# Delta pairs on raw q and k, their sums of squares on four column groups, and low parts of weight units in two operations

### What is the reference?

```python
def l2norm(x):
    xf = x.astype(jnp.float32)
    return xf * lax.rsqrt(jnp.sum(xf * xf, axis=-1, keepdims=True) + EPS)

qkv = jax.nn.silu(causal_dwconv(jnp.concatenate([dq, dk_, dv_], axis=-1), dn_conv_w[l]))
cq, ck, cv = jnp.split(qkv, [DN_QK, 2 * DN_QK], axis=-1)
cq = l2norm(cq.reshape(B, T, DN_HEADS, DN_DK))
ck = l2norm(ck.reshape(B, T, DN_HEADS, DN_DK))
...
do = gated_delta_chunkwise(cq, ck, cv, g, beta)
do = do * lax.rsqrt(jnp.mean(do * do, axis=-1, keepdims=True) + EPS) * dn_norm_g[l]

def gated_delta_chunkwise(q, k, v, g, beta):
    ...
    qc = to_chunks(q) * (dk ** -0.5)
    ...
    k_beta = kc * bc[..., None]
    A = jnp.where(strict, jnp.einsum('bhnid,bhnjd->bhnij', k_beta, kc) * L, 0.0)
    rhs = jnp.concatenate([vc * bc[..., None], k_beta * jnp.exp(G)[..., None]], axis=-1)
    sol = lax.linalg.triangular_solve(eye + A, rhs, left_side=True, lower=True, unit_diagonal=True)
    u, w = sol[..., :dv], sol[..., dv:]
    attn = jnp.where(causal, jnp.einsum('bhnid,bhnjd->bhnij', qc, kc) * L, 0.0)
    q_dec = qc * jnp.exp(G)[..., None]
    k_dec = kc * jnp.exp(G[..., -1:] - G)[..., None]
    chunk_dec = jnp.exp(G[..., -1])

    def step(S, inp):
        u_n, w_n, q_n, k_n, a_n, d_n = inp
        v_new = u_n - jnp.einsum('bhcd,bhdv->bhcv', w_n, S)
        o = jnp.einsum('bhcd,bhdv->bhcv', q_n, S) + jnp.einsum('bhij,bhjv->bhiv', a_n, v_new)
        S = S * d_n[..., None, None] + jnp.einsum('bhcd,bhcv->bhdv', k_n, v_new)
        return S, o
```

### Which lines change?

q and k are no longer normalised. After the silu, only k is transposed (16 fewer transposes of tiles there, and none back); the squares of q and k are summed over partitions by four matmuls with a stationary block of 128 x 32 ones, each into its own 32 partitions of one PSUM bank, that is, on its own quarter of TensorE's columns. Their result is copied, transposed in four tiles, and gives 16 numbers for each token of a chunk. The norm of k goes into factors of the rows (`rate`, `krate`, `rk`), the norm of q into the epsilon of the last norm (`obias`). The start of the inverse (`start_block`) stands ahead of the convolution of v, which stands in front of the levels for pairs 0 to 2, and in steps within the levels for pair 3. The scaling of k moves from GpSimd to VectorE. In every stage the subtraction for `wl` is done in pieces of 1024 columns.

```diff
     def lo_unit(pool, u, slot, size=2048):
         pool.wait_ge(w_hi, u + 1)
-        nc.gpsimd.tensor_tensor(wl[:, slot, 0:size], raw[:, slot, 0:size], wh[:, slot, 0:size].bitcast(F32),
-                                ALU.subtract).then_inc(w_lo, 1)
+        for c in range(0, size, 1024):
+            part = slice(c, c + 1024)
+            ins = nc.gpsimd.tensor_tensor(wl[:, slot, part], raw[:, slot, part], wh[:, slot, part].bitcast(F32), ALU.subtract)
+        ins.then_inc(w_lo, 1)
...
     POINTS = {
-        "pe": "qkT qT2 Grow kk At at vT u o oT".split(),
-        "act": "silA sq2 sd cinB cvq eR eE AT aT silB Uex uev osq osd ohi".split(),
-        "dve": "cvA ss qn eD A attn cvB T0 vb oss on oy olo".split(),
+        "pe": "kT sT Grow kk At at vT u o oT".split(),
+        "act": "silA sq cin dz eR eE rk AT aT silB Uex uev osq osd ohi".split(),
+        "dve": "cvA ssr wk eD A attn T0 cvB vb oss on oy olo".split(),
     }
...  delta_pe
-            panel_b(pe, u + 3, 4, 5)
+            panel_b(pe, u + 3, 4, 6)
             await_point(pe, "act", pp, "silA")
-            for a in range(4):
+            for e in range(2):
                 for c in range(NT):
-                    ins = pe.transpose(tile_of(PS, a, c), tile_of(cv, a, c), ident[:, :])
+                    pe.transpose(tile_of(PS, 2 + e, c), tile_of(cv, 2 + e, c), ident[:, :])
+            await_point(pe, "act", pp, "sq")
+            for g in range(4):
+                ins = mm(PS[32 * g:32 * g + 32, 0, :], ones[:, 0:32], work[:, 512 * g:512 * (g + 1)], start=True, stop=True)
             at_point(ins, "pe")
-            panel_b(pe, u + 3, 5, KD)
-            await_point(pe, "dve", pp, "qn")
-            for a, src in ((0, wE), (2, wkd)):
-                for e in range(2):
-                    for c in range(NT):
-                        ins = pe.transpose(tile_of(PS, a + e, c), tile_of(src, e, c), ident[:, :])
+            panel_b(pe, u + 3, 6, 7)
+            await_point(pe, "dve", pp, "ssr")
+            for c in range(NT):
+                ins = pe.transpose(PS[:, 1, c * P:(c + 1) * P], sums[:, c * P:(c + 1) * P], ident[:, :])
             at_point(ins, "pe")
-
-            await_point(pe, "act", pp, "cinB")
+            panel_b(pe, u + 3, 7, KD)
+            await_point(pe, "dve", pp, "wk")
+            for e in range(2):
+                for c in range(NT):
+                    mm(tile_of(PS, e, c), tile_of(cv, e, c), tile_of(cv, 2 + e, c), start=True, stop=True)
+            await_point(pe, "act", pp, "cin")
...
-            await_point(pe, "act", pp, "silB")
-            for e in range(2):
-                for c in range(NT):
-                    ins = pe.transpose(tile_of(PS, 6 + e, c), tile_of(cv, 4 + e, c), ident[:, :])
-            at_point(ins, "pe")
             if pp < 3:
+                turn_v(pe, pp, 6)
                 pe.wait_ge(fl_ev, GATES + q - KD + 2)
                 wide_mm(pe, q + 3, 3, 0, KD)
...
-            if pp == 3:
-                next_panel(pe, pp, 6)
             await_point(pe, "dve", pp, "T0")
...   in each level
-                next_panel(pe, pp, 2 if pp < 3 else 1)
+                next_panel(pe, pp, 1)
...   the products of the level
+                next_panel(pe, pp, 1)
...
+    def turn_v(pe, pp, bank):
+        await_point(pe, "act", pp, "silB")
+        for e in range(2):
+            for c in range(NT):
+                ins = pe.transpose(tile_of(PS, bank + e, c), tile_of(cv, 4 + e, c), ident[:, :])
+        at_point(ins, "pe")
...  delta_act
-            await_point(act, "pe", pp, "qkT")
-            act.activation(wE, PS[:, 0:2, :], ACT.Square)
-            at_point(act.activation(wX, PS[:, 2:4, :], ACT.Square), "act")
+            await_point(act, "act", pp, "silA")
+            at_point(act.activation(work[:, 0:2048], cv[:, 0:4, :], ACT.Square), "act")
             rounds(act, u + 4, 1)
-            await_point(act, "dve", pp, "ss")
-            at_point(act.activation(ssq, ssq, ACT.Sqrt), "act")
             act.wait_ge(w_used, u + 4)
-            act.activation(dz[:, 2 * pp:2 * pp + 2, :], PS[:, 6:8, :], ACT.Silu)
             at_point(act.activation(cin, PS[:, 4:6, :], ACT.Copy), "act")
-            await_point(act, "pe", pp, "qT2")
-            at_point(act.activation(cv[:, 0:4, :], PS[:, 0:4, :], ACT.Copy), "act")
+            at_point(act.activation(dz[:, 2 * pp:2 * pp + 2, :], PS[:, 6:8, :], ACT.Silu), "act")
...  delta_dve
-            await_point(dve, "act", pp, "sq2")
-            dve.tensor_reduce(ssq[:, 0:8], chunks(wE), AX.X, ALU.add)
-            dve_link(dve.tensor_reduce(ssq[:, 8:16], chunks(wX), AX.X, ALU.add))
-            at_point(dve.tensor_scalar(ssq, ssq, EPS, None, ALU.add), "dve")
-            await_point(dve, "act", pp, "sd")
-            dve_link(dve.reciprocal(ssq, ssq))
...
+            await_point(dve, "pe", pp, "kT")
+            at_point(dve.tensor_copy(sums, PS[:, 0, :]), "dve")
+            await_point(dve, "pe", pp, "sT")
+            dve_link(dve.tensor_scalar(ssq.rearrange("p (g c) -> p g c", g=4),
+                                       PS[:, 1, :].rearrange("p (c g s) -> p g c s", g=4, s=32)[:, :, :, 0], EPS, None, ALU.add))
+            dve_link(dve.reciprocal(rk2, ssq[:, 8:16]))
...   rate, krate and obias, on 128 x 8 elements each
+            tt(chunks(wkd[:, :, :]), chunks(PS[:, 2:4, :]), per_head(kdf, pp), ALU.mult)
+            at_point(tt(chunks(wkb[:, :, :]), chunks(PS[:, 2:4, :]), krate3.unsqueeze(3).to_broadcast([P, 2, NT, P]), ALU.mult),
+                     "dve")
...
             start_block(Tc, wU, level[1])
+            dve_link(tt(tiles(wE), tiles(wE), everywhere(seen), ALU.mult))
+            at_point(tt(wE, PS[:, 0:2, :], wE, ALU.mult), "dve")
             await_point(dve, "act", pp, "AT")
             at_point(start_block(Uc, wAT[:, :, :], level1T), "dve")
...
+            v_taps = conv_taps(dve, pp, 4, 6, cin)
+            if pp < 3:
+                for tap in v_taps:
+                    tap()
+                scaled_v(dve, pp, 6)
...   in each level
+                if pp == 3 and l < 4:
+                    v_taps[l]()
```

More of the change, by code:

```diff
@@ L10 @@
+import functools
 import itertools
@@ L1876, in two_blocks_kernel @@
     wE, wX, wT, wU = (work[:, 1024 * j:1024 * (j + 1)].rearrange("p (e t) -> p e t", e=2) for j in range(4))
-    cin = work[:, 2048:3072].rearrange("p (a b) -> p a b", a=2)
-    ssq = rstat[:, 0:16]
+    cin = wvb[:, :, :]
+    sums = work[:, 0:512]
+    ssq, rk2, rk = rstat[:, 0:16], rstat[:, 16:24], rstat[:, 24:32]
+    rate, krate, obias, oss = (rstat[:, 32 + 8 * j:40 + 8 * j] for j in range(4))
     Sst = place(86 * KB + 384, "Sst", [P, 2, P])
     POINTS = {
-        "pe": "qkT qT2 Grow kk At at vT u o oT".split(),
-        "act": "silA sq2 sd cinB cvq eR eE AT aT silB Uex uev osq osd ohi".split(),
-        "dve": "cvA ss qn eD A attn cvB T0 vb oss on oy olo".split(),
+        "pe": "kT sT Grow kk At at vT u o oT".split(),
+        "act": "silA sq cin dz eR eE rk AT aT silB Uex uev osq osd ohi".split(),
+        "dve": "cvA ssr wk eD A attn T0 cvB vb oss on oy olo".split(),
     }
@@ L1987, in delta_pe @@
             at_point(ins, "pe")
-            await_point(pe, "act", pp, "cvq")
+            await_point(pe, "act", pp, "dz")
             for e in range(2):
                 for c in range(NT):
-                    k = tile_of(cv, 2 + e, c)
-                    mm(tile_of(PS, 6 + e, c), k, k, start=True, stop=True)
-                    ins = mm(tile_of(PS, e, c), tile_of(cv, e, c), k, start=True, stop=True)
+                    kt = tile_of(cv, 2 + e, c)
+                    ins = mm(tile_of(PS, 6 + e, c), kt, kt, start=True, stop=True)
             at_point(ins, "pe")
             wide_mm(pe, q, 2, 0, KD)
-            for j, who, bank, src in ((1, "A", 4, wU), (2, "attn", 0, wX)):
+            for j, who, bank, src in ((1, "A", 4, wU), (2, "attn", 0, wE)):
                 await_point(pe, "dve", pp, who)
@@ L2055, in delta_pe @@
                 ins.then_inc(d_TU, 1)
-            next_panel(pe, pp, 2 if pp < 3 else 1)
+            if pp == 3:
+                turn_v(pe, pp, 4)
+            next_panel(pe, pp, 2)
             await_point(pe, "act", pp, "Uex")
+            await_point(pe, "dve", pp, "vb")
             pe.wait_ge(d_Um, 2 * ROUNDS * (pp + 1))
-            pe.wait_ge(d_scaled, 3 * (pp + 1))
+            pe.wait_ge(d_scaled, pp + 1)
             for e in range(2):
@@ L2124, in delta_pool @@
             u = ud + 6 * pp
[L2125 to L2129, removed]
+            los(pool, u + 4, 2)
             await_point(pool, "act", pp, "eR")
@@ L2132, in delta_pool @@
             pool.tensor_tensor(cv[:, 0:2, :], cv[:, 0:2, :], wX, ALU.mult).then_inc(d_scaled, 1)
-            los(pool, u + 5, 5 if pp < 3 else 4)
+            los(pool, u + 6, 4 if pp < 3 else 3)
     def delta_act(act):
@@ L2157, in delta_act @@
             at_point(act.activation(wE, wE, ACT.Exp, scale=-1.0), "act")
```

(61 more changed lines are left out.)

### Where does the old version spend its time?

How to read it: one execution, slowest core, us unless ns; L and a number is a source line. 1 busy time by engine, 2 the same in 40 slices (tenths; PEclk the granted TensorE clock), 3 DMA queues, 4 the chain that set the end, 5 groups by cost and what they waited for, 6 DMA issues and landing times.

```text
span 2405.5 us, 30144 instructions
## 1 busy us (share of the span) xinstructions
PE 2290.5 (95%) x12186; PEld 1841.5 (77%) x12186; DVE 1090.0 (45%) x1502; ACT 857.2 (36%) x860; POOL 875.6 (36%) x394
## 2 busy tenths in 40 slices
PE   7999999989999999999999999999999999999997
PEld 5888887766656778888877778778887777788786
DVE  6422104656754362220180632655465546877602
ACT  4322213347544342222233632333424244333312
POOL 3444443333312434435443243323223233343343
PEclk9999999999999999999999999999999999999998
DMA  4332323344322323322322122212121133323221
GB/s 134 97 100 92 88 96 93 79 53 66 95 76 79 116 84 98 98 86 95 97 88 79 36 79 88 89 48 76 53 71 53 52 134 94 99 88 94 71 95 71
DMA packets 162137, 203.36 MB, mean 85 GB/s; under 512 B 12204, under 2 KB 116983, under 8 KB 162039
## 3 DMA queue, kind: packets, MB, share of 16 engines
q1 hardware_dynamic: 155264, 197.16, 27.3%
q10 hardware_dynamic: 6775, 4.80, 0.7%
HBM read 191.45 MB, written 10.49 MB: 84 GB/s over the span
## 4 chain that ended last, share of the span: by engine, by line
PE 67%; DVE 19%; ACT 6%; issue 5%; POOL 1%; DMA 0%; DVEq 0%; ACTq 0%; SPq 0%; POOLq 0%
PE PS L209 18%; PE PS L211 17%; PE PS L210 17%; DVE work L591 2%; ACT wh L191 1%; POOL wl L200 1%; PE PS L236 1%; PE PS L237 1%; DVE cv L2200 1%; PE PS L238 1%; DVE h_lo L352 1%; DVE xT L683 1%; DVE work L587 1%; DVE work L596 1%; PE PS L1079 1%
## 5 line engine op out<-in xcount | busy, mean ns | idle before, releaser
L200 POOL TENSOR_TENSOR wl<-raw,wh 128x2048 fp32r<-128x2048 f32 (+1 forms) x214 | 790.2, 3693 | 1380.6 <-ACT wh L191 1380.5
L209 PE MATMUL PS<-h_hi,wh 128*128 128x512 f32 x1696 | 677.6, 400 | 14.1 <-POOL wl L200 4.0
L211 PE MATMUL PS<-h_hi,wl 128*128 128x512 f32 x1696 | 663.2, 391 | 0.0
L210 PE MATMUL PS<-h_lo,wh 128*128 128x512 f32 x1696 | 663.0, 391 | 0.0
L191 ACT ACTIVATE wh<-raw 128x2048 fp32r<-128x2048 f32 (+1 forms) x214 | 333.1, 1557 | 778.0 <-PE PS L211 715.0
L209 PEld LDWEIGHTS PS<-h_hi,wh 128*128 128x128 f32 x1696 | 319.9, 189 | 93.5 <-issue 10.0
L211 PEld LDWEIGHTS PS<-h_hi,wl 128*128 128x128 f32 x1696 | 319.7, 189 | 68.5
L210 PEld LDWEIGHTS PS<-h_lo,wh 128*128 128x128 f32 x1696 | 320.2, 189 | 63.1 <-issue 1.0
L209 PE MATMUL PS<-act_hi,wh 128*128 (+1 forms) x528 | 209.5, 397 | 4.8 <-POOL wl L200 1.8
L211 PE MATMUL PS<-act_hi,wl 128*128 (+1 forms) x528 | 209.3, 396 | 0.0
L210 PE MATMUL PS<-act_lo,wh 128*128 (+1 forms) x528 | 209.3, 396 | 0.0
(11 more groups left out here) (451 smaller groups left out, 2998.7 us busy)
## 6 DMA issues: line engine op xcount, KB each, us to landing
raw<-in_w_in_dram SPq DMA_DIRECT2D x96, 512.0 KB, 4.7
raw<-in_w_up_dram SPq DMA_DIRECT2D x82, 512.0 KB, 4.8
raw<-in_w_down_dram SPq DMA_DIRECT2D x132, 256.0 KB, 2.8
raw<-in_w_gate_dram SPq DMA_DIRECT2D x42, 512.0 KB, 4.0
raw<-in_w_in_dram SPq DMA_DIRECT2D x16, 256.0 KB, 3.6
raw<-in_w_out_dram SPq DMA_DIRECT2D x16, 256.0 KB, 2.8
raw<-in_w_ret_br_dram SPq DMA_DIRECT2D x8, 512.0 KB, 4.5
gates<-stage SPq DMA_DIRECT2D x16, 256.0 KB, 5.4
```

What stands on the lines that cost most here:

```text
L200: nc.gpsimd.tensor_tensor(wl[:, slot, 0:size], raw[:, slot, 0:size], wh[:, slot, 0:size].bitcast(F32), ALU.subtract).then_inc(w_lo, 1)
L209: nc.tensor.matmul(dst, sh, mh, start=start, stop=False)
L210: nc.tensor.matmul(dst, sh, ml, start=False, stop=False)
L211: return nc.tensor.matmul(dst, sl, mh, start=False, stop=stop)
```

### How long did it take before?

| | |
|---|---|
| median of 3 runs | 2406.43 us |
| the profiled execution, its own time | 2407.61 us |
| its span | 2405.5 us |
| TensorE busy | 2290.5 us, 95% of the span |
| VectorE, ScalarE, GpSimd busy | 1090.0, 857.2, 875.6 us |
| mean granted TensorE clock, share of full speed | 0.983 |
| the four delta pairs | about 1480 to 1950 us of the span |
| TensorE busy from 1490 to 1600 us | 105.21 of 110 us |
| TensorE busy from 1600 to 1710 us | 104.12 of 110 us |
| subtraction that gives `wl` of a unit of 2048 columns, GpSimd | median over all its forms 4.562 us |

### What happened to the run time?

The kernel needs nearly the same time, 0.48% less.

The changed kernel took 2395.86 us (median of 15 runs, 2390.55 to 2400.87); the kernel before took 2408.21 us in as many runs beside it (2401.68 to 2413.2). The ratio is 0.9952 with a 95% interval of 0.9944 to 0.996: 0.5% faster, some 12 us. The profiled execution has a span of 2391.7 us where that of before had 2405.5 us.

What follows compares the result with a forecast made beforehand. TensorE, busy for 95% of the span, was taken as the bound. Waits for q and k (10 us), silu and v (5), minus new v waits (4), plus TensorE work (2) made 13 us less: 2393 us, range 2382 to 2404.

Steps and rivals of the forecast that it cites:

- the split elsewhere: zero: Outside the delta pairs: cutting the low-part subtraction means shorter blocks for VectorE and a slightly later low part; zero gain.
- what the new order of the pairs costs: Delta pairs 0 to 2: v's convolution ends later than the filler ahead of its transposes; 1.5 us each, 4 us in all.
- the 1 us a pair that was left to it: Delta pairs, wait for normalised q and k, 13.9 us in four: 1 us a pair stays, about 10 us go.
- the waits for silu (2.7 us) and for v in the last pair (3.5 us): Delta pairs: these two TensorE waits should mostly go, about 5 us.
- groups that run together: Delta pairs, four float32 products of 512 columns: 0.9 us if column groups run together; the favourable bound, 1.6 us less a pair.
- groups in turn: Delta pairs, the same four products: 3.6 us if column groups do not run together; the other bound, 1.1 us more a pair.
- the figure of the forecast: TensorE's own work in the delta pairs, after transposes removed and added and the four products: 2 us less in all.
- The strongest way to the other side: Column groups in turn, v's convolution making TensorE wait 4 us a pair, late split subtractions: about 2414 us; slower had 0.08.
- late low parts: Every stage, within the slower case: split subtractions reach TensorE late; no separate size given.

### Why was the prediction right in its number and wrong in its reason?

**The measured outcome.** The kernel went from 2408.21 to 2395.86 us because GpSimd's subtraction for the low part of weights was cut in two, so that VectorE, some of whose instructions cannot run beside it, is held for half as long: one addition on 16 numbers took 4.10 us before and 1.89 us with the cut. With this cut alone the kernel took 2396.44 us (2407.72 us before, ratio 0.9951); with the new delta pairs alone it took 2407.75 us (ratio 1.0004). The forecast of 2393 us with a range of 2382 to 2404 us holds the time, but the whole gain had been placed in the delta pairs, and there mostly in their new form. That the sum came out is luck: the cut gave 11.3 us where nothing had been put, and the new pairs gave nothing where 13 us had been put.

**The step that failed first: "the split elsewhere: zero".** The forecast had put the cut at nothing outside the delta pairs: shorter blocks for VectorE, a slightly later low part. It was known from the profile that one addition on 16 numbers took 4.10 us because GpSimd's 4.60 us operation was running. The forecast used this inside the delta pairs only. But the same GpSimd operation is done for every weight unit, all through the kernel, and where a late VectorE is what TensorE waits for, it counted. With the cut alone TensorE's wait in retention fell from 6.6 to 2.7 us, that in the sparse attention from 5.2 to 3.2 us, and the old pairs' wait for q and k from 13.9 to 11.5 us. It would have been found by asking for VectorE instructions that lasted far longer than others of the same shape and that released TensorE, in every stage: one subtraction of 128 x 512 elements in retention took 4.50 us where 0.69 us is the least.

**The step that failed second: what the new order of the pairs costs.** The forecast had the waits fall by 15 us and 4 us come back, for v. The wait for q and k did fall from 13.9 to 4.4 us, near the 1 us a pair that was left to it; the waits for silu (2.7 us) and for v in the last pair (3.5 us) did go. But v's wait in pairs 0 to 2 was 3.5 us each, 10.6 us, and not 1.5 us (which is 4.5 us in three pairs; 4 had been entered). And the attention tile was not in the sum at all: its transposes waited 1.7 us in each of four pairs, 6.7 us, because a starting block of the levels now stood ahead of its mask. In the last pair the levels themselves waited 1.9 us for such a block. In all TensorE waited 28.2 us in the pairs before and 30.7 us after. With mask, tile and v's convolution put first again in pairs 0 to 2, and nothing else changed, the kernel took 2381.32 us, 14.5 us less; the waits fell by 14.6 us. That is also 15.1 us less than with the cut alone (2396.44 us), where 13 us had been forecast for the new pairs. So the shorter chain for q and k was worth what had been forecast for it, and preparing the levels ahead of the tile and of v's convolution gave it all back.

**What held, and what held by luck.** The four products with ones, each on its own quarter of the columns, took 1.06 us together in the kernel after:

```profile
1602.86 1.06 PE L1980 MATMUL PS<-work,ones 128*32 128x512 f32 x8
```

(the eight are two halves of each product). 0.9 us had been said for groups that run together, 3.6 us for groups in turn. At full clock a pair keeps TensorE busy for 107.5 us in the new form, and for 108.06 us in the old form with pieces of 512 columns (the row has the stretch and its length, the busy time of each engine with its instructions, TensorE's first, and the granted clock, 1.00):

```profile
1493.62:1604.75 111.13, 108.06 (x998) 91.74 (x997) 56.93 (x103) 39.63 (x35) 37.89 (x27) 1.00 0.22 68
```

That is 0.5 us less a pair and 2 us in all, the figure of the forecast. But the forecast had taken it between two bounds, 1.6 us less a pair for groups that run together and 1.1 us more for groups in turn. The groups ran together and only 0.5 us came. The measured terms (24 transposes at 0.123 us gone, 1.06 us for the four products, 0.60 us for four new transposes) give 1.3 us; where the other 0.8 us went no run separates. Of the 24 transposes, 8 are on the way to tokens, as only those of q go there, and 16 on the way back. The page TensorEngine Tiling (Array Packing) of the Trainium skill, section Key Properties, says that tiles operate independently and in parallel; the trace agrees for four 128 x 32 tiles in float32, 1.06 us.

**What the forecast left out of every wait.** It priced a wait at its own length. Behind the 3.54 us wait for v the granted clock was 0.50, and TensorE needed 109.37 us for the work of a pair that takes it 107.50 us without that wait. This adds 1.9 us to each of three pairs after. The pairs of before lost 0.9 us each in the same way (108.92 us on average, and 108.06 us at a clock of 1.00), so the clock accounts for 1.0 us of the 1.9 us by which a pair became longer.

**The strongest way to the other side**, by which the kernel would have become slower, was a wait of 4 us a pair for v, with column groups in turn and late low parts. The first came nearly true (3.5 us). The other two did not: the groups ran together, and TensorE's waits for low parts over the whole span went from 6.3 to 7.3 us only.

### What carries over to other kernels?

When an instruction of VectorE lasts several times as long as others of its shape, look for a GpSimd operation that ends just before it, and cut that operation into pieces, in every stage where it is used: here pieces of 1024 columns gave 11 us and pieces of 512 gave 29 us (part of it clock, see below), for 55 and 131 us more of busy time on an engine that was idle for most of the span. When work is moved forward on an engine, list what it moves back, and ask for each item when it is wanted: in the second pair the blocks for the levels were ready at 1625.9 and 1633.4 us and first read at 1649.5 us, while the tile and v behind it were wanted at once. And test the parts of a change apart, even if the sum comes out as forecast.

### What did the runs show of the hardware that was not expected?

A VectorE instruction that is held waits for the end of the GpSimd instruction that runs beside it, however small it is itself, and not for a share of it: the addition on 16 numbers took 4.10, 1.89 and 0.78 us with GpSimd operations of 4.60, 2.40 and 1.29 us. Between two pieces VectorE gets its turn, and GpSimd then waits in its own right: two pieces took 4.76 us undisturbed and 5.33 us with a VectorE instruction on 128 x 512 elements between them. The page SBUF — State Buffer of the Trainium skill, section SBUF: two separate sides, calls this an exclusive lock on a shared port pair, held for the whole instruction, with the other side fully blocked; the three durations agree with it. Not every form is held. With pieces of 1024 columns in the old pairs, a reciprocal from SBUF on 16 numbers took 0.25 us from 1609.19 us on, and the multiplication on 8 numbers right behind it took 1.76 us, both beside one GpSimd piece that ended at 1611.21 us; the same reciprocal takes 0.25 us with GpSimd idle. The convolution's taps on PSUM took 0.74 us each throughout, while one of the six on SBUF took 2.77 us, and not 0.74 us, beside another GpSimd operation in the new pairs with the mask put first.

The gain was not in proportion to the piece: half the length gave 11 us, a quarter 29 us. A chain of small instructions that is let go between two pieces can be caught again by the next: in the old pairs the addition on 16 numbers and the multiplication on 8 together took 4.27, 3.65 and 1.46 us with operations of 2048, 1024 and 512 columns. The two profiled executions, with pieces of 1024 and of 512 columns, show where the second step comes from. TensorE's idle time fell by 10.1 us (104.8 to 94.7 us). The wait for q and k gave 8.9 us of it (11.5 to 2.6), the sparse attention 2.0 us (3.2 to 1.2) and retention 1.6 us (2.7 to 1.1), while the waits for low parts grew by 2.9 us (7.2 to 10.1). The busy time for the same 12186 matmuls fell by 10.7 us (2292.3 to 2281.6), with a mean granted clock of 0.982 and 0.987; in the three delta pairs measured with pieces of 512, in which no long wait is left, it was 1.00. So about half of the step is clock. Some of that is chance of the execution: with pieces of 1024 alone, runs of one and the same kernel took from 2391.64 us, at a clock of 0.986, to 2400.18 us, at 0.981.
